# The last four mixer tiles transposed by TensorE in place of a DMA transpose, and the orders around them set anew

### What is the reference?

```python
h = _layernorm(ALPHA * h + 0.5 * _swiglu(h, w_ffn1_in[l], w_ffn1_out[l]), ln1_g[l], ln1_b[l])
h = _layernorm(ALPHA * h + _parallel_mixer(h, ...), ln2_g[l], ln2_b[l])
h = _layernorm(ALPHA * h + _memory_attention(h, mem, ...), ln3_g[l], ln3_b[l])
h = _layernorm(ALPHA * h + 0.5 * _swiglu(h, w_ffn2_in[l], w_ffn2_out[l]), ln4_g[l], ln4_b[l])

# the end of _parallel_mixer
o = _hgrn2_chunk_scan(heads(q), heads(key), heads(i), heads(log_f))
o = o * lax.rsqrt(jnp.mean(jnp.square(o), axis=-1, keepdims=True) + RMS_EPS) * gnorm
o = o.reshape(b_, s_, D_HGRN) * jax.nn.silu(g)
p = _causal_multiscale_pool(v, pool_w, pool_scale)
merged = jnp.concatenate([o, p], axis=-1).astype(h.dtype)
return merged @ w_out
```

### Which lines change?

For tiles 12 to 15 the DMA transpose of `on` is replaced by four TensorE transposes into a PSUM bank (a new use, `ont`, of the bank that also holds `sc`) and one ScalarE activation from there into `MT`. The semaphores that stood for the DMA's landing are replaced for those tiles by the bank's full and free counts. The planned times of the mixer and attention steps, of the LayerNorm steps and of the weight loads of the second FFN are set anew, and with them the order of the instructions on every engine.

```diff
--- before.py
+++ after.py
@@ -35,9 +35,9 @@
 HT = 228.4
 STEP = 3.46
 YT = 4.75
-PACE = dict(lead=16.844, win=59.927, tile0=59.656, ltile=23.86, a1=9.972, atile1=10.84, atile2=9.464, f2=34.164, step2=4.098)
-FX = (-38.334, -19.782, -19.824, -12.787)
-WI2 = (-84.046, -68.868, -63.043, -53.054)
+PACE = dict(lead=16.795, win=59.866, tile0=59.358, ltile=23.86, a1=10.26, atile1=10.84, atile2=9.931, f2=34.531, step2=4.386)
+FX = (-38.213, -21.477, -19.255, -11.165)
+WI2 = (-81.938, -72.151, -59.996, -50.215)
 M0 = F1 + 2 * HT - PACE["lead"]
 WIN = PACE["win"]
 TILE = WIN / 4
@@ -52,13 +52,14 @@
 STEP2 = PACE["step2"]
 HT2 = 40 * STEP2 + 16 * YT
 
-MIX = dict(sc=-3.688, mask=-1.008, pm=1.775, add=3.666, mul=0.982, sb=7.196, o=4.872, osq=6.569, ostd=6.688, osg=2.552,
-           on=11.24, on_tr=9.096, pool=0.22, pool_xt=3.804, out=20.918)
-ATT = dict(exp=5.517, rec=5.714, norm=9.692, et=9.226, out=19.857)
-
-KV = 3.568
+MIX = dict(sc=-2.884, mask=-0.895, pm=1.775, add=3.849, mul=-4.177, sb=7.322, o=5.22, osq=6.848, ostd=6.247, osg=3.388,
+           on=10.312, on_tr=7.599, ont=17.115, ont_xt=14.677, pool=1.01, pool_xt=8.97, out=20.918)
+ATT = dict(exp=5.405, rec=5.714, norm=8.803, et=5.773, out=19.857)
+
+KV = 2.295
+LATE = 12
 PB = dict(sc=2, pm=3, o=4, pool=5, as1=0, as2=4)
-LN = dict(mom=0.285, var=1.827, std=1.7, cen=3.588, nrm=6.78, nb=8.565, store=8.235, tr=11.686)
+LN = dict(mom=0.432, var=1.856, std=1.624, cen=3.908, nrm=6.824, nb=7.78, store=8.504, tr=9.758)
 
 
 def t_ffn(f, half, s):
@@ -192,6 +193,8 @@
             plan.append((b + MIX["pm"], PB["pm"], ("pm", i)))
         plan.append((b + MIX["o"], PB["o"], ("o", i)))
         plan.append((b + MIX["pool"], PB["pool"], ("pool", i)))
+        if i >= LATE:
+            plan.append((b + MIX["ont"], PB["sc"], ("ont", i)))
     for i in range(NT):
         for hp in range(2):
             plan.append((t_a(i) + 1.75 * hp, PB["as1" if i < 8 else "as2"] + hp, ("as", i, hp)))
@@ -1259,7 +1262,10 @@
                 key = ("o", i)
                 e.wait_ge(full(key), after(key))
                 if i >= 2:
-                    e.wait_ge(sem(f"m_ont{i % 2}"), 16 * (i // 2))
+                    if i - 2 < LATE:
+                        e.wait_ge(sem(f"m_ont{i % 2}"), 16 * (i // 2))
+                    else:
+                        e.wait_ge(full(("ont", i - 2)), after(("ont", i - 2)))
                     e.wait_ge(sem("m_orstd"), i - 1)
 
                 for h in range(4):
@@ -1293,8 +1299,30 @@
                 e.tensor_tensor(on[i % 2].rearrange("p (a b) -> p a b", a=4), ps(key).rearrange("p (a b) -> p a b", a=4),
                                 sgf[i % 4], ALU.mult).then_inc(free(key), 1)
 
+        def mix_on_pe(e):
+            for i in range(LATE, NT):
+                yield t_tile(i) + MIX["ont"]
+                key = ("ont", i)
+                e.wait_ge(free(("o", i)), after(("o", i)))
+                bank_free(e, key)
+                transposes(e, key, [on[i % 2][:, c * 128:(c + 1) * 128] for c in range(4)]).then_inc(full(key), 1)
+
+        def mix_on_act(e):
+            for i in range(LATE, NT):
+                yield t_tile(i) + MIX["ont_xt"]
+                key = ("ont", i)
+                e.wait_ge(full(key), after(key))
+                mt_free(e, i)
+                e.activation(MT[i % 2][:, 0:4, :], bank_bf16(key, KC)[:, 0:4, :], AF.Identity).then_inc(free(key), 1)
+
+        def ont_done(e, i):
+            if i < LATE:
+                e.wait_ge(sem(f"m_ont{i % 2}"), 16 * (i // 2 + 1))
+            else:
+                e.wait_ge(free(("ont", i)), after(("ont", i)))
+
         def mix_on_sp(e):
-            for i in range(NT):
+            for i in range(LATE):
                 yield t_tile(i) + MIX["on_tr"]
                 e.wait_ge(free(("o", i)), after(("o", i)))
                 mt_free(e, i)
@@ -1346,7 +1374,7 @@
                 for nh in range(2):
                     yield t_y(16 + i, nh)
                     key = ("y", 16 + i, nh)
-                    e.wait_ge(sem(f"m_ont{i % 2}"), 16 * (i // 2 + 1))
+                    ont_done(e, i)
                     e.wait_ge(free(("pool", i)), after(("pool", i)))
                     e.wait_ge(sem("wmo_gn"), nh + 1)
                     bank_free(e, key)
@@ -1449,13 +1477,13 @@
         @block.tensor
         def _(e):
             weave(x_tr_pe(e), ffn_first_pe(e), ffn_a_pe(e, 0), ffn_out_pe(e, 0), prep_pe(e),
-                  mix_proj_pe(e), mix_sc_pe(e), mix_pm_pe(e), mix_o_pe(e), mix_pool_pe(e), mix_out_pe(e),
+                  mix_proj_pe(e), mix_sc_pe(e), mix_pm_pe(e), mix_o_pe(e), mix_on_pe(e), mix_pool_pe(e), mix_out_pe(e),
                   att_sc_pe(e), att_out_pe(e), ffn_a_pe(e, 1), ffn_out_pe(e, 1))
 
         @block.scalar
         def _(e):
             weave(ln_load_act(e), const_act(e), x_xt_act(e), ffn_silu_act(e, 0), prep_act(e),
-                  mix_proj_act(e), mix_log_act(e), mix_exp_act(e), mix_decay_act(e), mix_osq_act(e), mix_pool_act(e),
+                  mix_proj_act(e), mix_log_act(e), mix_exp_act(e), mix_decay_act(e), mix_osq_act(e), mix_on_act(e), mix_pool_act(e),
                   att_exp_act(e), att_norm_act(e), ffn_silu_act(e, 1))
 
         @block.vector
```

### What did one profiled run look like?

How to read it: one execution, slowest core, us unless ns; L and a number is a source line. 1 busy time by engine, 2 the same in 40 slices (tenths; PEclk the granted TensorE clock), 3 DMA queues, 4 the chain that set the end, 5 groups by cost and what they waited for, 6 DMA issues and landing times.

```text
span 1346.5 us, 20645 instructions; the slowest of 8 cores (1333.8 to 1346.5 us)
## 1 busy us (share of the span) xinstructions
PE 1294.0 (96%) x6540; PEld 612.3 (45%) x6540; DVE 639.4 (47%) x915; ACT 319.7 (24%) x725; POOL 244.3 (18%) x438
## 2 busy tenths in 40 slices
PE   5999999999999999999998979999999999999996
PEld 4444444554444444444443434444444444444442
DVE  2312134521111566387887977767433552221354
ACT  1112211122222004446363433332111001111000
POOL 2533100100000002032333432222221000000000
PEclk9999999999999999999999989999999999999998
DMA  8999987789866955643677898899995225443031
GB/s 163 118 165 172 138 139 163 147 130 146 129 118 132 172 143 112 136 96 97 142 177 208 183 210 202 205 168 149 213 169 98 94 79 141 78 79 63 17 110 63
DMA packets 134359, 183.94 MB, mean 137 GB/s; under 512 B 89968, under 2 KB 94064, under 8 KB 131696
## 3 DMA queue, kind: packets, MB, share of 16 engines
q0 software_dynamic: 25488, 88.16, 40.6%
q1 hardware_dynamic: 108480, 93.42, 27.8%
q10 hardware_dynamic: 288, 1.05, 0.2%
HBM read 199.30 MB, written 39.39 MB: 177 GB/s over the span
## 4 chain that ended last, share of the span: by engine, by line
PE 86%; DVE 4%; DMA 3%; issue 3%; SPq 1%; ACT 1%; POOL 1%; DVEq 0%; POOLq 0%; ACTq 0%
PE ps L423 85%; DMA arena<-arena 2%; SPq L577 1%; DMA arena<-wf_in 1%; DVE arena L506 1%; DMA arena<-x 1%; DVE arena L1098 1%; DVE arena L550 0%; DVE arena L523 0%; PE ps L431 0%; PE ps L1249 0%; DVE arena L1132 0%; ACT arena L1400 0%; DVE arena L1118 0%; DVE arena L554 0%
## 5 line engine op out<-in xcount | busy, mean ns | idle before, releaser
L423 PE MATMUL ps<-arena 128*128 128x512 bf16 (+2 forms) x6080 | 1273.0, 371 | 24.5 <-DMA arena<-arena 11.1
L423 PEld LDWEIGHTS ps<-arena 128*128 128x128 bf16 x6080 | 587.5, 98 | 691.5 <-issue 42.0
L706 DVE SCALAR_TENSOR_TENSOR arena<-arena,ps 128x512 bf16<-128x512 f32 x176 | 121.0, 688 | 378.7 <-PE ps L423 375.6
L682 ACT ACTIVATE arena<-ps 128x512 f32<-128x512 f32 x132 | 78.8, 597 | 288.1 <-PE ps L423 288.1
L506 DVE SCALAR_TENSOR_TENSOR arena<-arena,ps 128x512 f32<-128x512 f32 x128 | 87.4, 683 | 112.7 <-PE ps L423 112.4
L738 POOL DMA_DIRECT2D arena<-wf_in x88 | 48.1, 546 | 444.4 <-PE ps L423 419.5
L550 DVE SCALAR_TENSOR_TENSOR arena<-arena 128x1024 f32<-128x1024 f32 x64 | 82.1, 1283 | 67.6 <-POOL arena L538 67.6
L523 DVE BATCH_NORM_STATS2 arena<-arena 128x6 f32<-128x512 f32 x128 | 88.7, 693 | 19.4 <-DVE arena L506 18.7
L536 POOL TENSOR_SCALAR arena<-arena 128x1 f32<-128x1 f32 x64 | 16.3, 254 | 408.9 <-DVE arena L529 408.8
L554 DVE SCALAR_TENSOR_TENSOR arena<-arena 128x1024 f32<-128x1024 f32 x64 | 81.6, 1275 | 1.2 <-DVE arena L550 1.1
L687 ACT ACTIVATE arena<-ps 128x512 f32<-128x512 f32 x44 | 26.2, 598 | 134.7 <-PE ps L423 134.7
(11 more groups left out here) (108 smaller groups left out, 450.8 us busy)
## 6 DMA issues: line engine op xcount, KB each, us to landing
arena<-wf_in POOLq DMA_DIRECT2D x88, 512.0 KB, 7.5
resid<-arena SPq DMA_DIRECT2D x48, 512.0 KB, 4.5
arena<-resid SPq DMA_DIRECT2D x48, 512.0 KB, 4.6
arena<-wf_out POOLq DMA_DIRECT2D x44, 256.0 KB, 10.6
out<-arena SPq DMA_DIRECT2D x16, 512.0 KB, 2.6
arena<-x SPq DMA_DIRECT2D x14, 512.0 KB, 6.1
arena<-lngb POOLq DMA_DIRECT2D x10, 512.0 KB, 12.8
arena<-wmi POOLq DMA_DIRECT2D x4, 1024.0 KB, 20.1
```

The source lines that it names most:

```text
L423: ins = e.matmul(out, l, r, start=(i == 0), stop=(i == n - 1))
L682: e.activation(sg[n % 2], ps(key), AF.Silu).then_inc(free(key), 1)
L706: e.scalar_tensor_tensor(H[:, hslot(f, j), tg * TG:(tg + 1) * TG], sg[n % 2], factor, ps(uk), ALU.mult, ALU.mult).then_inc(free(uk), 1)
```

### How fast was the old version?

| what | before |
|---|---|
| median time, 3 executions | 1344.89 us (1344.88 to 1348.62) |
| the profiled execution's own time | 1348.11 us |
| its span, slowest core | 1346.5 us (cores 1333.8 to 1346.5) |
| TensorE matmul busy | 1294.0 us (96%) |
| VectorE busy | 639.4 us (47%) |
| ScalarE busy | 319.7 us (24%) |
| GpSimd busy | 244.3 us (18%) |
| granted TensorE clock, mean of the core | 0.988 to 0.993 of full speed |
| share of TensorE in the chain that ended last | 86% (DMA 3%, VectorE 4%) |

### What was predicted before the run?

TensorE was taken to bound the kernel over the whole run, with gaps where the change acts. Terms 4.4 + 1.5 + 1 - 1.6 gave about 5 us gained, so 1340 us, range 1331 to 1349 us.

### Did it help?

The edit cost 0.67% of the run time.

The kernel after the change takes 1359.44 us (median of 15 executions, 1349.3 to 1461.6), the kernel before, over as many, 1348.52 us. The ratio of the times is 1.0067, 95% interval 1.0045 to 1.0088: slower by about 9 us. (The ratio is not the quotient of the two medians, since executions in which the cores of one die ran at a lower clock are left out of it.) The 1344.89 us that the forecast started from was the median of only three executions. The profiled execution took 1363.4 us.

A forecast was written before the change was run, and what follows sets the result against it.

The forecast's parts named there:

- The two gaps ahead of the last mixer projections: TensorE idling 3.43 and 1.98 us behind mixer tiles' DMA transposes; predicted to shrink by about 2.9 and 1.5 us.
- SyncE's queue loses four issues: Four issues of 1.17 us or more leave SyncE's queue, so LayerNorm and attention transposes leave earlier; worth 1.5 us.
- the new orders may take or give a few: Allowance on the summed gain for the changed instruction orders: a few us either way.
- Shorter gaps keep the clock up: TensorE's matmuls behind the long gap: 24 took 5.75 us against roughly 5.3 elsewhere; worth 1 us in all.
- TensorE pays 1.6 us for the four tiles: On TensorE, the four tiles' added transposes cost about 1.6 us, subtracted from the gain.
- The way to the slower side: In-order TensorE waits 2 to 3 us per tile for VectorE's product: about 1350 us; slower by over 0.3% given 0.22.

### Why was the prediction wrong?

Forecast was 1340 us, 5 us faster than the 1344.89 us on record; measured is 0.67% slower, with 1359.44 us in the median against 1348.52 us. That the kernel before takes 3.6 us more over 15 executions than over three is no fault of the mechanism, but it is part of the distance to 1340 us. **The main cause is a new order in SyncE's queue that came with the change: the residual load of each attention tile moved from ahead of the tile's DMA transpose to behind it.** With the old order put back by one number, the whole change takes 1.0016 (0.9985 to 1.0047) of the time before instead of 1.0067; the new order, made alone in the kernel that has only the new TensorE transposes, takes that kernel from 1.0008 to 1.0111. With the transpose behind the load TensorE waited 2.9 us a core for the output projections of attention tiles 4 to 7, with the transpose ahead of it 11.3 us. By the ratios the order is worth about 7 of the 9 us; their intervals are wide (1.0045 and 1.0047 just overlap), so the share is rough.

- *The two gaps ahead of the last mixer projections shrink by 4.4 us together.* Right, and right in size: 6.3 us a core before, 2.1 us after, and 1.8 us with the transposes alone. The prices held: four transposes took 0.39 us together and their eviction 0.58 us.
- *SyncE's queue loses four issues, so the transposes behind them leave earlier, worth 1.5 us; the new orders may take or give a few.* **This is the step that failed.** The change of the queue was counted in issues taken out, and the order of what stays in was not read, though the diff had the number that turns it (the planned time of the attention transpose's issue, 9.226 to 5.773). Ahead of the output projections of attention tiles 4 to 7 TensorE waited 6.4 us a core after, 2.4 us before, which took back what the mixer's projections gave. The whole change left the idle time of 690 to 840 us where it was (17.7 us a core for 18.0 us); with the queue's old order it was 16.0 us. Over all attention tiles the waits for the DMA transposes of attention weights were 10.4 us a core after, 2.4 us before.
- *Shorter gaps keep the clock up, worth 1 us.* Hardly seen: from 760 to 800 us the granted clock was 0.91 on the slowest core before and after. By the clock's records a core had the lower of its two levels for 8.5 us of the stage from 690 to 840 us after and 11.5 us before, in the mean of eight cores, but for 20.9 and 22.7 us of the whole span; by an estimate from these, half of the difference, that is under 1 us.
- *TensorE pays 1.6 us for the four tiles.* Right: four times 0.39 us.
- *The way to the slower side: TensorE waits 2 to 3 us per tile ahead of its transposes for VectorE's product.* It did not come: these waits were 0.3 us a core in sum, 1.4 us under the old orders.
- *What lies behind the stage stays as it was.* The sum took this silently, since TensorE had no gap from 812 to 930 us in the slowest core's timeline. After the change six of eight cores idle between 840 and 1030 us, 4.6 us in the mean and 16.3 us on the slowest core, half of the mean for weights of the second FFN and half for transposes of attention weights. The time is that of the slowest of eight cores, so such a wait counts in full where it falls on that core. With the new TensorE transposes alone the mean core idled 2.2 us less between 690 and 840 us, and the kernel was no faster (1.0008 of the time before): the mean core took 1341.8 us for 1342.5 us, the slowest, in the median, 1352.5 us for 1350.5 us, neither clear of the noise.

Why the weights come late more often even with the transposes alone is open. With the queue's old order put back into the change, the idle time between 840 and 1030 us halved in one profile (4.6 to 2.3 us a core). Those for attention transposes fell from 2.3 to 0.2 us, while those for weights stayed (2.3 and 2.1 us), and they were no smaller with the transposes alone (3.3 us). So the weights' lateness is not shown to be an effect of that order.

### What carries over to other kernels?

When planned times are set anew, list each queue's order before and after, and look first for a large transfer that changes places with one that an engine waits for. A gap on the critical engine is worth only the distance to the next thing not ready: ask what that engine meets next, when it comes 4 us earlier. And where the time is that of the slowest of eight cores, price a change on the core that is last: here the new transposes under the old orders took 2.2 us of TensorE's idling out of the mean core between 690 and 840 us, and nothing measurable out of the time.

### What did the runs show of the hardware?

DMA transposes from SBUF to SBUF and loads of weights from HBM, on two queues, were both slow while in flight together: 94 GB/s over 20 us on one core, where the same kernel with one load ahead of the transpose moved 247 GB/s, with the 16 DMA engines counted busy in both. A weight packet took 1.5 us for 0.33 us, a transpose packet 0.23 us for 0.03 us. That the two slow each other is read from these records; no run moved the weight load.

The Trainium skill, page "Advanced Engine Details and Errata", section "X-Bar Transpose (TRN2)", says that transposing DMAs on this chip are as fast as plain ones. The packets of this trace agree only in part. With few weight packets beside them (9 in the same 4 us) 1821 transpose packets of 256 bytes took 26 ns each, 9.8 bytes per ns, near the 12.3 of a weight packet (4096 bytes in 333 ns) but below the 25 of a residual packet (4096 bytes in 164 ns). Beside a weight load in full flight (28 packets in 4 us) the trace disagrees: 242 transpose packets, 230 ns each.

The page "DMA: Bandwidth & Descriptors" of the Trainium skill, section "Queues, rings and completion order", has each DMA engine take turns between the queues that have work. That both kinds of packet are slow at the same time fits. Turns alone do not explain that both together move less (43 GB/s from 782 to 790 us on that core, counted from the packets, with both still under way); what does is open.

While TensorE idled for 15.63 us the granted clock fell to 0.56 of 2.4 GHz in the mean of 786 to 798 us, near the lower of its two levels, 1.2 GHz; the 24 matmuls after the wait took 7.70 us, and the same 24 after a wait of 1.76 us, with the queue's old order put back into the change, 5.40 us. After the wait of 4.32 us in the whole change, with the clock at its lower level from 786.0 to 792.8 us, they took 8.06 us. These two waits so cost 2 to 3 us more than their length, the shorter no less than the longer.
